# Routing one-hots: one compare for both, and the gate weights applied by ScalarE from the second block on

## The edit

From block 2 on (`b` of 1 and above) a gate step has one compare of 2048 columns that makes both one-hots, and ScalarE then multiplies the first one by the weights with 8 activations of 128 columns, one per token, whose scale is a column of the float32 tile `T3f`. The one-hots then have three buffers, and `gm` follows its `oh` by two steps of the list, not one. In block 1 the compare is the same and the multiply stays on VectorE, with two buffers. The transposed indices are evicted in another layout, and the weights by an activation of their own.

```diff
-def route_steps():
+def route_steps(b):
     def gates(i, k):
         out.append(("oh", i, k))
-        if k:
-            out.append(("gm", i, k - 1))
+        lag = 2 if b else 1
+        if k >= lag:
+            out.append(("gm", i, k - lag))
         if k == 15:
-            out.append(("gm", i, 15))
+            out.extend(("gm", i, j) for j in range(16 - lag, 16))
...
-    T3 = at(12032, 384).rearrange("p (x t) -> p x t", x=3)
+    T3 = at(12032, 256).rearrange("p (k x s) -> p k x s", k=16, x=2)
+    T3w = at(12544, 128)
+    T3f = at(209920, 128, F32)
...
-    OH = [[at(41984 + 4096 * k + 2048 * x, 1024).rearrange("p (n i t) -> p n i t", i=128, t=2) for x in range(2)] for k in range(2)]
+    OH = [at(41984 + 4096 * k if k < 2 else 205824, 2048).rearrange("p (x n i t) -> p x n i t", x=2, i=128, t=2) for k in range(3)]
...
             elif kind == "gm":
-                e.wait_ge(sig("oh"), (b, i, k))
-                o1, o2 = OH[k % 2]
+                e.wait_ge(sig("ohw" if b else "ohv"), (b, i, k))
+                oh = OH[k % 3 if b else k % 2]
                 for half in range(2):
                     pt = take(o_banks, ("gm", b, i, k, half)).rearrange("p (t n) -> p t n", t=4)
                     for q in range(4):
                         tp, t = 2 * half + q // 2, q % 2
-                        ins = h.matmul(pt[:, q, :], lhsT=o2[:, tp, :, t], rhs=o1[:, tp, :, t], start=True, stop=True)
+                        ins = h.matmul(pt[:, q, :], lhsT=oh[:, 1, tp, :, t], rhs=oh[:, 0, tp, :, t], start=True, stop=True)
...
+        def weight(b, i, k):
+            o1 = OH[k % 3][:, 0]
+            e.wait_ge(sig("oh"), (b, i, k))
+            for n in range(4):
+                for t in range(2):
+                    x = 8 * k + 2 * n + t
+                    ins = act(o1[:, n, :, t], o1[:, n, :, t], AF.Identity, scale=T3f[:, x:x + 1])
+            sig("ohw").then_inc(ins, (b, i, k))
...
             elif kind == "tr":
                 e.wait_ge(sig("trr"), (b, i))
                 if i or b:
-                    e.wait_ge(sig("oh"), (b, i - 1, 15) if i else (b - 1, 3, 15))
-                sig("T3").then_inc(act(T3.rearrange("p x t -> p (x t)"), o_banks.of(("trr", b, i)).bitcast(BF16)[:, 0:384], AF.Identity), (b, i))
+                    p = (b, i - 1, 15) if i else (b - 1, 3, 15)
+                    e.wait_ge(sig("ohw" if p[0] else "ohv"), p)
+                pt = o_banks.of(("trr", b, i)).bitcast(BF16)
+                if b:
+                    own.then_inc(act(T3f, pt[:, 256:384], AF.Identity))
+                    c = own.n
+                else:
+                    act(T3w, pt[:, 256:384], AF.Identity)
+                sig("T3").then_inc(act(T3.rearrange("p k x s -> p x k s"), pt[:, 0:256].rearrange("p (x k s) -> p x k s", x=2, k=16),
+                                       AF.Identity), (b, i))
+                if b:
+                    e.wait_ge_n(own, c)
+
+            elif kind == "oh" and b and k:
+                weight(b, i, k - 1)
             elif kind == "gm":
+                if b and k == 14:
+                    weight(b, i, 15)
...
         def onehot(b, i, k):
-            o1, o2 = OH[k % 2]
+            oh = OH[k % 3 if b else k % 2]
             n = (b * 4 + i) * 16 + k
-            if n >= 2:
-                e.wait_ge(sig("gmm"), ((n - 2) // 64, (n - 2) // 16 % 4, (n - 2) % 16, 1))
+            if b and k >= 3:
+                e.wait_ge(sig("gmm"), (b, i, k - 3, 1))
+            elif b and (i or b > 1 or k == 0):
+                e.wait_ge(sig("gmm"), (b, i - 1, 15, 1) if i else (b - 1, 3, 15, 1))
+            elif n >= 2 and not b:
+                e.wait_ge(sig("gmm"), (b, (n - 2) // 16, (n - 2) % 16, 1))
             if k == 0:
                 e.wait_ge(sig("T3"), (b, i))
-
-            def tok(x):
-                return T3[:, x, 8 * k:8 * k + 8].rearrange("p (n t) -> p n t", t=2).unsqueeze(2).to_broadcast([128, 4, 128, 2])
-
-            io = iota2.unsqueeze(1).to_broadcast([128, 4, 128, 2])
-            c = own.then_inc(tt(o1, io, tok(0), ALU.is_equal))
-            own.then_inc(tt(o2, io, tok(1), ALU.is_equal))
-            e.wait_ge_n(own, c)
-            sig("oh").then_inc(tt(o1, o1, tok(2), ALU.mult), (b, i, k))
+            io = iota2.unsqueeze(1).to_broadcast([128, 8, 128, 2])
+            tok = T3[:, k].rearrange("p x (n t) -> p (x n) t", t=2).unsqueeze(2).to_broadcast([128, 8, 128, 2])
+            c = sig("oh").then_inc(tt(oh.rearrange("p x n i t -> p (x n) i t"), io, tok, ALU.is_equal), (b, i, k))
+            if b == 0:
+                w = T3w[:, 8 * k:8 * k + 8].rearrange("p (n t) -> p n t", t=2).unsqueeze(2).to_broadcast([128, 4, 128, 2])
+                e.wait_ge_n(sig("oh"), c)
+                sig("ohv").then_inc(tt(oh[:, 0], oh[:, 0], w, ALU.mult), (b, i, k))
```

More of the change, by code:

```diff
@@ L124, in cost @@
     return COST[step[0]]
-ROUTE = route_steps()
+ROUTE = [route_steps(b) for b in range(NB)]
 PLE = [("sq", k) for k in range(8)] + [("fn", 0), ("fr", 0)] + [("xn", k) for k in range(4)] + [("pg", j) for j in range(8)] + \
@@ L140, in order @@
     out = []
-    first = [("r", 0) + s for s in ROUTE]
+    first = [("r", 0) + s for s in ROUTE[0]]
     acc = 0.0
@@ L173, in order @@
     for b in range(NB):
-        steps = [("r", b + 1) + s for s in ROUTE] if b + 1 < NB else []
+        steps = [("r", b + 1) + s for s in ROUTE[b + 1]] if b + 1 < NB else []
         ws = [cost(s[2:]) for s in steps]
```

## The computation

```python
def peer_ffn(xn, w_q, keys1, keys2, u_tab, v_tab):
    q = (xt @ w_q).reshape(T, PEER_HEADS, 2, PEER_HALF)
    s1 = jnp.einsum('thd,kd->thk', q[:, :, 0], keys1)
    s2 = jnp.einsum('thd,kd->thk', q[:, :, 1], keys2)
    v1, i1 = lax.top_k(s1, PEER_TOPK)          # 16 of 128 keys
    v2, i2 = lax.top_k(s2, PEER_TOPK)
    cand = (v1[..., :, None] + v2[..., None, :])...
    top, pos = lax.top_k(cand, PEER_TOPK)
    eidx = jnp.take_along_axis(cidx, pos, axis=-1)
    g = jax.nn.softmax(top.astype(jnp.float32), axis=-1)
    ...
    a = jax.nn.gelu(jnp.einsum('td,thkd->thk', xc, u_tab[ec]), approximate=False)
    return jnp.einsum('thk,thkd->td', gc * a, v_tab[ec])
```

## Baseline

| what | value |
|---|---|
| median of 3 runs | 3388.69 us (3382.08 to 3530.63) |
| profiled execution | 3379.25 us, span of its slowest core 3377.7 us |
| spans of the 8 cores | 3334.8 to 3377.7 us |
| TensorE matmul busy | 2734.3 us (81%) |
| VectorE busy | 2022.7 us (60%) |
| ScalarE busy | 1351.5 us (40%) |
| dense stage with routing of blocks 2 to 4 | about 1450 to 2800 us of the span |

### One profiled run, no edit

One profiled execution on the slowest core, in us unless ns is written; L12 is line 12 of the kernel. 1 busy time (PEld: TensorE's weight loads), 2 busy tenths in 40 slices (PEclk: granted clock), 3 DMA queues, 4 the chain that ended last, 5 costly groups with the idle time before them and its releaser, 6 DMA issues.

```text
span 3377.7 us, 52976 instructions; the slowest of 8 cores (3334.8 to 3377.7 us)
## 1 busy us (share of the span) xinstructions
PE 2734.3 (81%) x16392; PEld 1318.4 (39%) x16392; DVE 2022.7 (60%) x5630; ACT 1351.5 (40%) x2523; POOL 79.5 (2%) x164
## 2 busy tenths in 40 slices
PE   6865777767544687787999998989899898999996
PEld 2335433333222233344444444434444443444442
DVE  5644513878564477788279788538888743232334
ACT  4556886777523223334224334322333432221222
POOL 1000000000000000000000000000000000000000
PEclk9987899989776899999999999999999999999998
DMA  8279597587569789876657777675777767665662
GB/s 178 57 170 120 104 119 175 104 157 157 149 164 156 217 207 206 195 196 176 209 162 205 196 192 191 177 209 175 187 203 191 186 180 209 192 183 184 182 181 69
DMA packets 290607, 580.20 MB, mean 172 GB/s; under 512 B 20448, under 2 KB 158048, under 8 KB 277088
## 3 DMA queue, kind: packets, MB, share of 16 engines
q1 hardware_dynamic: 149728, 426.92, 43.6%
q0 software_dynamic: 8512, 82.78, 18.2%
q10 hardware_dynamic: 132096, 67.11, 8.4%
HBM read 566.19 MB, written 164.63 MB: 216 GB/s over the span
## 4 chain that ended last, share of the span: by engine, by line
PE 48%; DVE 23%; DMA 11%; issue 9%; ACT 6%; SPq 1%; another core or an unknown queue 1%; DVEq 1%; ACTq 0%
PE p_all L881 17%; PE p_all L896 17%; DVE s_all L1201 14%; ACT s_all L949 6%; DMA gm<-s_all 5%; DMA s_all<-u 3%; PE p_all L868 2%; DMA s_all<-s_all 2%; PE p_all L653 2%; DVE s_all L1204 2%; PE p_all L910 2%; PE p_all L792 1%; DVE s_all L1407 1%; PE p_all L842 1%; DVE s_all L1403 1%
## 5 line engine op out<-in xcount | busy, mean ns | idle before, releaser
L949 ACT ACTIVATE s_all<-p_all 128x256 bf16<-128x256 f32 (+5 forms) x2196 | 1150.0, 578 | 1886.8 <-PE p_all L881 1060.0
L1201 DVE TENSOR_TENSOR s_all<-s_all 128x1024 bf16<-128x1024 bf16 (+7 forms) x1692 | 1112.4, 696 | 613.8 <-ACT s_all L949 432.4
L881 PE MATMUL p_all<-s_all 128*128 128x512 bf16 x4096 | 1020.2, 394 | 93.5 <-DMA s_all<-u 93.4
L896 PE MATMUL p_all<-s_all 128*128 128x512 bf16 x4096 | 969.2, 381 | 13.7 <-DVE s_all L1201 13.6
L881 PEld LDWEIGHTS p_all<-s_all 128*128 128x128 bf16 x4096 | 401.2, 101 | 565.9 <-issue 159.3
L896 PEld LDWEIGHTS p_all<-s_all 128*128 128x128 bf16 x4096 | 402.0, 98 | 506.8 <-issue 31.1
L1201 DVE TENSOR_TENSOR s_all<-s_all,p_all 128x512 f32<-128x512 f32 (+1 forms) x320 | 219.5, 686 | 469.5 <-PE p_all L896 403.6
L868 PE MATMUL p_all<-s_all 128*128 128x128 bf16 x2048 | 179.0, 228 | 206.4 <-DVE s_all L1201 138.3
L868 PEld LDWEIGHTS p_all<-s_all 128*128 128x128 bf16 x2048 | 140.3, 101 | 288.0 <-issue 255.6
L949 ACT ACTIVATE s_all<-s_all 128x512 f32<-128x512 f32 (+4 forms) x244 | 142.0, 593 | 126.8 <-DVE s_all L1201 105.9
L792 PE MATMUL p_all<-s_all 128*128 128x512 bf16 x512 | 162.8, 401 | 3.1 <-issue 1.8
(11 more groups left out here) (102 smaller groups left out, 1202.7 us busy)
## 6 DMA issues: line engine op xcount, KB each, us to landing
s_all<-u SPq DMA_DIRECT2D x512, 256.0 KB, 4.3
s_all<-v SPq DMA_DIRECT2D x256, 512.0 KB, 5.8
gm<-s_all ACTq DMA_DIRECT2D x64, 1024.0 KB, 9.1
s_all<-gm SPq DMA_DIRECT2D x64, 1024.0 KB, 7.3
u<-peer_u POOLq DMA_DIRECT2D x64, 512.0 KB, 9.9
v<-peer_v POOLq DMA_DIRECT2D x64, 512.0 KB, 9.2
s_all<-w SPq DMA_DIRECT2D x96, 256.0 KB, 3.1
s_all<-xb SPq DMA_DIRECT2D x16, 512.0 KB, 10.3
```

The costliest lines, as they stand in the source:

```text
L881: ins = h.matmul(pt, lhsT=Ub[n % 4][:, c, :], rhs=xn2[b % 2][:, c, :], start=c == 0, stop=c == 7)
L896: ins = h.matmul(pt, lhsT=Vb[k % 4][:, s, :], rhs=Aall[:, (G * 16 + s) % 32, :], start=s == 0, stop=s == 15)
L949: return h.activation(out=out, in_=in_, func=func, **kw)
L1201: return h.tensor_tensor(out=out, in0=in0, in1=in1, op=op)
```

## On the chip

The kernel now needs 1.5% more time.

The kernel after takes 3435.07 us (median of 4 runs, 3432.24 to 3437.71) beside 3385.39 us of the kernel before, measured with it: a ratio of 1.015, 95% interval 1.0131 to 1.017. It is slower by about 50 us; 3355 us was forecast. One of the four times behind the median of the kernel before, 3530.63 us, fell in a slower state of the chip; all other times told here are from outside it.

The account below looks back on a forecast made before the run. In the dense stage with the routing of blocks 2 to 4, TensorE was taken to set the pace, nearly full. The terms gave 3385 - 40 - 8 + 20 = 3357 us; predicted 3355 us, 3300 to 3415 in 8 of 10 cases.

Parts of the forecast that it names:

- the price of a weight activation: Gate steps from block 2 on: eight ScalarE activations of 128 columns at 0.20 us each, 1.6 us per step, 307 us in all.
- the forecast's own sum: Group 3's gate steps: ScalarE needs 0.6 + 1.5 x (1.2 + 1.6) = 4.8 us per tick, TensorE about 4.7.
- where 10 had been put: Group 3 of block 2, with 2 gate steps per tick: some 10 us lost because ScalarE has too much work.
- the strongest way to the other side: Runs of gates: activations take 0.3 us or more, gelus come late, TensorE drains; about 3430 us. Slower by over 2%: 0.11.
- the relief of VectorE: Gate steps from block 2 on: VectorE does 0.95 us less per step, 182 us over 192 steps; 40 of 65 us waits counted.
- The third step: VectorE's gate steps: one compare of 1.22 us in place of two operations of 0.72 us each.
- The 8 us put down for it in block 1: Block 1, VectorE nearly the bound: 0.23 us less in each of 64 steps, 15 us, of which 8 counted.
- -40, -8 and +20 us: Fewer waits for VectorE from block 2 on; block 1's saving; ScalarE's loss in group 3, some 10 plus perhaps 10 in delays.
- the forecast's other way: The case of about 3430 us: in runs of gates TensorE drains and its granted clock falls, as to 0.86 in a dip.

## Afterwards

### Why the forecast of a small gain was wrong

**The main cause.** From block 2 on the weights went to ScalarE. In the stretches where the 16 gate steps (8 tokens each) of a block's last group follow one another, ScalarE could not keep up. These three stretches grew from 45.7, 54.0 and 53.9 us to 64.7, 69.2 and 69.7 us: 50 us, all of the loss (3385.4 to 3435.1 us). With the weights of this last group alone put back on VectorE, and the rest of the change left in, they took 46.9, 54.5 and 54.6 us and the kernel 3378.7 us. With half of ScalarE's weight work in them left out, and every step still passing over ScalarE, they took 49.5, 56.8 and 56.7 us. With the same instructions spread over more ticks (a tick is one `h` and one `y` step of TensorE), the kernel took 3355.8 to 3359.5 us. That is less than the 3370 to 3382 us of the kernel before on the same chip, as packed gate steps wait for free PSUM banks in the kernel before too (5.1 us in each of the two later stretches; much of the rest lies ahead of block 2's routing, where the edit changed nothing).

**The step that failed first: the price of a weight activation.** The forecast took 0.20 us for a ScalarE instruction of 128 columns, from 0.30 us for 256 columns and 0.60 us for 512, and so 1.6 us per gate step. It measured 0.31 us in bursts of eight (39.9 us for 128), 2.5 us per step. Put into the forecast's own sum, a tick's work for ScalarE is 0.6 + 1.5 x (1.2 + 2.5) = 6.2 us against TensorE's 4.7, and not 4.8: 1.5 us too much in each of 11 ticks, 16 us per stretch, where 15.2 and 15.8 us were measured. In block 2, with two gate steps per tick, it gives 8.0 us for each of 8 ticks, 64 us; 64.7 us was measured. The loss there was 19.0 us, where 10 had been put. The forecast had named this case, 0.3 us or more per activation and 3430 us, as the strongest way to the other side.

Two things were read wrongly in the price. The 512-column instructions are gelus that stand alone, so their 0.60 us is a whole length; the 0.30 us of the 256-column ones is their share of a burst, and one of them lasts 0.39 us. And the weights are of another form than any row of before. The length of a record for 128 columns depends on the form: an eviction from PSUM without a scale column lasts 0.278 us, a weight, in place in SBUF with a stride and with its scale read from a column, 0.434 us:

```profile
L952 ACT ACTIVATE s_all<-p_all 128x128 f32<-128x128 bf16 x12 | 3.3, 278 | 30.6 <-PE p_all L862 30.6
L952 ACT ACTIVATE s_all<-s_all 128x128 bf16<-128x128 bf16 x1536 | 476.7, 434 | 74.1 <-DVE s_all L1228 67.8 <-ACT s_all L952 6.0
```

How much of the difference is the scale column, the stride or the place of the data, no run isolates.

The Trainium skill, "ScalarE: Activation LUTs", section "What ACT_TABLE_LOAD costs", gives 186 ns + 0.833 ns per column for an activation with immediate scale and bias, about 93 ns more for each operand that is a pointer to a column, and an overlap of about 93 ns between neighbours. An estimate by it is 0.31 us for the evictions and 0.29 us for the weights back to back. The trace agrees: 0.30 us (131.4 us for 433) and 0.31 us. For a single weight the same figures give 0.39 us, and its record in the gates-only stretch lasts 0.445 us.

**The second step that failed: the relief of VectorE was not worth 40 us, although there were 40 us to be had.** The forecast valued VectorE's lighter gate steps at 40 us less waiting. With the multiply taken away from both engines, groups 0 to 2 of the three blocks ran 55 us shorter than before. With the multiply on ScalarE they were 4 us shorter than before in the kernel after. Beside a kernel with all multiplies on VectorE, ScalarE's help there gave 3.5 us, no more than kernels with the same code differ.

What the forecast left out is that the multiply is on the way from the compare to the gate matmul wherever it stands. TensorE waits for the last one-hots of each group, which come late because lookup work stands ahead of them in VectorE's list. On VectorE the multiply is 0.6 us of that way; on ScalarE it is 2.5 us, behind a gelu or evictions. Two kernels with the same work for VectorE in these groups show it: with the weights on ScalarE groups 0 to 2 took 1197.8 us, and without any multiply 1151.2 us. The wait changed its name. From 1900 us to the end of block 4's routing, outside the stretches of gate steps alone, the gate matmuls had waited 41.9 us for VectorE; in the kernel after they waited 38.6 us for ScalarE.

The ticks in which these groups end did not get shorter: 12.2 and 16.1 us before, 12.9 and 17.4 to 18.8 us after. That they grew is not ScalarE's doing: with the multiply on VectorE and the rest of the change left in, they are 13.6 and 18.5 to 18.8 us in block 3. The likely reason, not isolated, is the new order, which leaves three gate matmul steps at a group's end and not two. When the last two gate matmul steps of two of the three groups were put a little later in the list, those ticks fell to 3.9 and 7.8 us, the third stayed at 19 us, and the kernel took 3333.1 to 3338.1 us, beside 3378.7 us with the steps in place.

**The third step: the merged compare saved nothing.** The forecast put one compare of 2048 columns, 1.22 us, against two operations of 0.72 us. That 0.72 us is the mean of a group that also holds longer operations of the same shape, the products of G with the gelu, 1.1 us each. In a stretch where the two can be told apart, the 1024-column operations of the gate steps take 0.61 us each (29.5 us for 48), so two take 1.22 us, as the merged one does. With it, and the multiply on VectorE everywhere, VectorE was busy for 2025.4 us (2022.7 before), and the kernel took 3381.1 us beside 3369.8 to 3381.7 us of the kernel before on the same chip. The 8 us put down for it in block 1 were not there to be had. For the same reason the whole change took 125 us of work from VectorE and not 197.

**The sum.** The forecast's terms were -40, -8 and +20 us. Measured were about -4, 0 and +50 us.

**The clock.** As named in the forecast's other way, TensorE's granted clock sank where TensorE was left waiting: from 0.96 to 0.90 on average over such a stretch of gate steps, in which TensorE's own busy time grew from 49.2 to 53.5 us, 4.4 of the 15 us. It came back with the stalls removed (0.95 with half of the weights).

**What stays open.** Whether the new order alone lengthens the groups' ends was not isolated. Half of the weights left the stretches 2 to 3 us longer than the weights on VectorE did; whether that is the passing over ScalarE was not isolated. Nor was what part of a weight activation's length comes from its scale column.

### What to carry to other kernels

Work moved to an idle engine has to be priced in the densest run of such steps, not on the average: ScalarE was at 52% over the span and at 89% in the 69 us that counted. Price a short instruction by a row of the same form (where its operands lie, whether its scale is a column), or at the time of the next longer one until it is measured. A mean over a group of one shape can mix different operations: 0.72 us was read where 0.61 us was true, and it made a saving out of nothing. If an operation is moved between a producer and a consumer, its new latency is paid where the consumer already waits. Placing the consumer later in its engine's fixed list gave 36 us in groups 0 to 2; relieving the producer by moving the multiply gave 3.5 us at most.

### What the runs showed of the hardware

- A ScalarE activation of 128 columns in SBUF, in place, with a scale read from a column takes as long in a burst as one of 256 columns from PSUM without one: 0.31 and 0.30 us. A single record of the first lasts 0.445 us, of the second 0.39, and one of 128 columns from PSUM without a scale column 0.278.
- Two VectorE tensor-tensor operations (bf16, with an operand repeated along the columns) of 1024 columns back to back (0.61 us each) take as long as one of 2048 (1.22 us).
- After the stall at 1993 us in the kernel after, eight `h` matmuls took 2.79 us, and 1.89 us in undisturbed ticks: matmuls behind a wait of 4.5 us, and one of 2.3 us, ran in part at the lower of the clock's two levels, 1.2 GHz (the first line below: half of the full clock from 1993 to 1999 us). A stall of TensorE costs more than its own length. The Trainium skill, "TensorE: Matmul & The Clock Gate", section "HAM oscillation — how this bites in real kernels", tells of such repeated falls of the clock where matmuls wait between bursts; the granted clock of 0.86 in the window around this stall agrees in kind:

```profile
1993.00:1999.00 6.00, 3.21 (x19) 1.90 (x20) 2.54 (x5) 5.53 (x20) 0.00 (x0) 0.50 0.00 0
1980.00:2005.00 25.00, 18.27 (x99) 9.05 (x98) 16.68 (x35) 14.85 (x47) 0.00 (x0) 0.86 0.67 141
```
